# Two weight chunks in one DMA with rows of 16 KB in the ring stage of a hybrid block

## The chip, the cores and the metric

The kernel runs on 1 core of one Trainium2 chip. The metric is the device time of one execution in microseconds (us), median of the runs shown. Everything is computed in float32, but for a small bias product in bfloat16 pieces.

## What is computed

One layer over 256 latent tokens of width 1024 (and 256 context tokens): adaLN-modulated norm, one input projection, gated linear attention and a Hyena long convolution side by side, a gated sum, an output projection, and then a mixture of experts. The change is in the experts, which are, cut to what matters:

```python
def moe(h, w_router, b_router, w_up, b_up, w_down, b_down):
    top_val, top_idx = lax.top_k(logits, TOP_K)          # 4 of 32
    gates = ...
    for e in range(N_EXPERTS):
        u = t @ w_up[e] + b_up[e]                        # 1024 -> 2048
        glu = jnp.minimum(u[:, 0::2], SWIGLU_LIMIT)
        lin = jnp.clip(u[:, 1::2], -SWIGLU_LIMIT, SWIGLU_LIMIT)
        a = glu * jax.nn.sigmoid(SWIGLU_ALPHA * glu) * (lin + 1.0)
        out = out + gates[:, e:e + 1] * (a @ w_down[e] + b_down[e])   # 1024 -> 1024
```

The weights of one expert are 12 MiB, those of all 32 are 384 MiB, each read once from memory.

## The kernel before, in words

The program has a mixer part (the first third of the span) and a ring stage, in which the experts run. SP (SyncE) issues nearly all loads; TensorE does the products; VectorE and ScalarE the activations between.

An expert's weights are 12 chunks of 1 MiB, each [128 rows, 2048 float32], so 8 KB a row. Chunks 0 to 7 are the up-projection (one for each 128 of its 1024 inputs), 8 to 11 the down-projection. In memory (`wexp`, shape [32, 12, 128, 2048]) one chunk is contiguous.

The ring in SBUF has 18 places of one chunk. `place(e, c)` gives chunk c of expert e its place: chunks go in groups of 6, and three groups fill the ring, so a group takes the places of the group three before it, 18 chunks earlier. `turn_of(e, c)` says how often the place has been filled before.

The tokens routed to an expert are worked on in items of up to 32 tokens. An expert with several items runs the up-projection for each in turn over the same eight chunks, then the down-projection for each. Experts run in an order set by the router's counts (`order`, `bounds`, `lasts`), which seats heavy and light ones alternately. 51 items come out in this run.

SP's program of the stage (L305 to L389): the first 18 chunks are fetched while the mixer part still runs, one by one, as SBUF comes free (L341 to L364). Then `group(e, g, owner, place_e)` (L369) fetches six chunks at a time. For each it waits until TensorE has used the chunk that lies in the place for the last time (`up_used`, counted up at L854 after each up chunk, or `down_used`, after each down chunk at L889; `last` is the last item of the expert that owned the place), and issues the DMA in `chunk` (L336). The fetch of a chunk raises the semaphore of its place: `place_loaded(s)` gives a semaphore for each of the 18 places, eight of which it shares with the mixer part's own ring of units of 1 MiB (`wmix`), with their earlier count as an offset.

```python
                for n in range(GROUP):
                    c = GROUP * g + n
                    freed = GROUP * (1 - g) + n
                    if freed < KT:
                        sp.wait_ge(sem("up_used"), KT * last + (freed + 1))
                    else:
                        sp.wait_ge(sem("down_used"), 4 * last + (freed - KT + 1))
                    chunk(e, c, place(place_e, c))
```

TensorE's program of the stage: `weights(c, m, s)` waits for the semaphore of the chunk's place and returns its columns. `up` (L854) does four products over 512 columns per chunk, `down` (L889) eight over 256 columns; each is recorded as two matmuls by the profile, so that x8 of L854 is one up chunk, x64 all eight, and x16 of L889 one down chunk. Between up and down of an item lie the gather of the next item's rows (L789, L796), the bias (L802), the wait for the activation and its transposes (L868), and between items of the down-projection the scatter of results (L809) and transposes (L898).

Of the kernel before, what the change touches and what calls it, by code (L numbers as in the profile page):

```python
# [26 lines left out]
P = 128  # L27
# [10 lines left out]
E = 32  # L38
# [34 lines left out]
RING, GROUP, CHUNKS = 18, 6, 12  # L73


def place(e, c):

    return GROUP * ((2 * e + 1 + c // GROUP) % 3) + c % GROUP


def turn_of(e, c):

    return (2 * e + 1 + c // GROUP + 2) // 3
# [22 lines left out]
def build_program(nc, vecs, cons, xt, zt, hw, hw4, window, wmix, wr, wgk, wrouter, brouter,  # L106
                  wexp, bup, bdown, out):
    with ExitStack() as ctx:
        made = {}

        def sem(name):
            if name not in made:
                made[name] = ctx.enter_context(nc.semaphore(name))
            return made[name]
# [10 lines left out]
        chunks = mem[:, (REGIONS + 9 - RING) * 2048:(REGIONS + 9) * 2048]  # L125
# [21 lines left out]
            assert PLACE[at:at + n] == list(range(r, r + n))  # L147
            return regions[:, at:at + n, :].rearrange("p r n -> p (r n)")

        def place_loaded(s):  # L150


            j = s - 9
            if 0 <= j < 8:
                return sem(f"ring_loaded{j}"), 8 + (j < 4)
            return sem(f"chunk_loaded{s}"), 0

        def routed(step):
            return ROUTE.index(step) + 1
# [138 lines left out]
        def _(sp):  # L298
# [32 lines left out]

            def chunk(e, c, where):

                src = wexp[e, c] if isinstance(e, int) else wexp[bass.ds(e, 1), c].rearrange(
                    "a p n -> (a p) n")
                sp.dma_start(chunks[:, where * 2048:where * 2048 + 2048],  # L336
                             src).then_inc(place_loaded(where)[0], 16)

            sp.wait_ge(sem("z_mm"), KT)  # L341
            chunk(0, 11, place(0, 11))
            for c in range(7, 11):
                sp.wait_ge(sem("unit_done"), 4 * 15 + c - 6)
                chunk(0, c, place(0, c))
            sp.wait_ge(sem("act_ready"), HEADS)
            for c in range(3):
                chunk(0, c, place(0, c))
# [16 lines left out]
            def expert_at(q):  # L365

                return sp.value_load(order[0:1, bass.ds(q, 1)], min_val=0, max_val=E - 1)

            def group(e, g, owner, place_e):  # L369


                last = sp.value_load(lasts[0:1, owner:owner + 1] if isinstance(owner, int) else
                                     lasts[0:1, bass.ds(owner, 1)], min_val=0, max_val=MAXI - 2)
                for n in range(GROUP):
                    c = GROUP * g + n
                    freed = GROUP * (1 - g) + n
                    if freed < KT:
                        sp.wait_ge(sem("up_used"), KT * last + (freed + 1))
                    else:
                        sp.wait_ge(sem("down_used"), 4 * last + (freed - KT + 1))  # L380
                    chunk(e, c, place(place_e, c))

            group(1, 1, 0, 1)
            with sp.Fori(0, E - 4, 3) as m:
                for s in range(2, 5):
                    e = expert_at(m + s)
                    group(e, 0, m + (s - 2), s)
                    group(e, 1, m + (s - 1), s)
# [6 lines left out]
        def _(pe):  # L395
# [97 lines left out]
            for n in range(8):  # L493
                t, c = n // 4, (n % 4) // 2 + 2 * (n % 2)
# [5 lines left out]
                g, at = 64 * (n % 2), n % 4 // 2 * 512  # L500
# [34 lines left out]
            for k in range(KT):  # L535

                g = k % 3
# [303 lines left out]

            def weights(c, m, s):

                loaded_sem, before = place_loaded(place(s, c))
                pe.wait_ge(loaded_sem, 32 * m + 16 * (before + turn_of(s, c)))
                return chunks[:, place(s, c) * 2048:place(s, c) * 2048 + 2048]

            def up(i, first, m, s):

                pe.wait_ge(sem("xe_ready"), i + 1)  # L850
                for k in range(KT):
                    w = weights(k, m, s)
                    for q in range(4):
                        last = mm(bank[0][32 * q:32 * q + 32, :], xe[:, k % 2, k // 2, :],  # L854
                                  w[:, q * 512:q * 512 + 512], start=False, stop=(k == KT - 1))
                    last.then_inc(sem("up_used"), 1)
                pe.wait_ge(sem("xrow_ready"), i + 2)
                pe.wait_ge(sem("y_ready"), first + 1)
                pe.wait_ge(sem("pick_ready"), i + 3)
                turn_rows(half(2, 1))  # L860
                rows()
                pe.wait_ge(sem("glu_ready"), i + 1)
                pe.wait_ge(sem("lin_ready"), i + 1)
                pe.wait_ge(sem("bsel_ready"), i + 2)
                bias()
                pe.wait_ge(sem("a_ready"), i + 1)
                for b in range(2):
                    last = pe.transpose(bank[1][:, b * P:b * P + P], am[:, b * P:b * P + P], ident)  # L868
                last.then_inc(sem("turned"), 1)
# [8 lines left out]
            def down(i, m, s):  # L878


                pe.wait_ge(sem("y_ready"), i + 1)
                pe.wait_ge(sem("back_ready"), i + 1)
                scatter()
                pe.wait_ge(sem("aT_ready"), i + 1)
                for u in range(4):
                    w = weights(8 + u, m, s)
                    for a in range(2):
                        for q in range(4):
                            last = mm(bank[2][32 * q:32 * q + 32, 0:256], aT[:, a, u, :],  # L889
                                      w[:, a * D + q * 256:a * D + q * 256 + 256],  # L890
                                      start=(u == a == 0), stop=(u == 3 and a == 1))
                    last.then_inc(sem("down_used"), 1)
                    if u == 0 and not (isinstance(m, int) and 3 * m + s + 2 > E):
                        load_edge(m, s + 2)
                    if u == 1:
                        pe.wait_ge(sem("spread_ready"), i + 1)
                        for t in range(TT):
                            last = pe.transpose(bank[1][:, 256 + t * P:][:, 0:P], spread[:, t, :], ident)  # L898
                        last.then_inc(sem("spread_turned"), 1)
                pe.wait_ge(sem("back_ready"), i + 2)  # L900
# [27 lines left out]
            n = pe.value_load(bounds[0:1, E:E + 1], min_val=E, max_val=MAXI - 1)  # L928
# [893 lines left out]
```

## Time and profile before

| | |
|---|---|
| three runs, us | 1461.9, 1463.96, 1465.2; median 1463.96 |
| the profiled execution, us | 1465.3 |
| its span, first to last instruction, us | 1463.5 |
| mean granted TensorE clock | 0.938 |
| TensorE matmuls busy | 1304.0 us, 89% |
| VectorE, ScalarE, GpSimd busy | 360.3, 264.0, 24.6 us |
| bytes moved by DMA, mean rate | 482.50 MB, 330 GB/s |
| fetches of `wexp` | 384 of 1024 KB |

The numbers of the sections below are from one profiled execution, whose own time stands beside its span. "L336" is line 336 of the kernel before. Times in a timeline are microseconds from the start of the span. SPq is SP's queue of instructions. "DMA share" is the mean busy share of the 16 DMA engines; records of overlapping packets let it go a little above 1. "DMA to landing" runs from the issue of a transfer to the arrival of all of it. PEclk is the granted TensorE clock, 1.00 the higher level (2.4 GHz).

### The profile page before, as it was taken

The page shows a single profiled execution, that of the slowest core. Times are in us where ns is not written, and L with a number is a line of the kernel's source. Part 1 is how long each engine was busy: PE and PEld are TensorE (multiplying, and loading weights), DVE is VectorE, ACT ScalarE, POOL GpSimd, SP SyncE. Part 2 cuts the span into 40 slices and gives each one's busy share as a digit, 9 for nine tenths or more (in the row PEclk, how much of TensorE's full clock was granted, in tenths as well). Part 3 has the DMA queues.
Part 4 walks back from the last instruction along what each step waited for, and adds up shares of the span by engine and source line. Part 5 has one row for each costly group of instructions (what it writes and reads, how often), then busy time and mean ns, then how long its engine had stood idle before and what let it go on. Part 6 is the DMA issues. An engine that isn't in the chain of part 4 may idle for free.

```text
span 1463.5 us, 29673 instructions
## 1 busy us (share of the span) xinstructions
PE 1304.0 (89%) x11340; PEld 674.6 (46%) x11341; DVE 360.3 (25%) x992; ACT 264.0 (18%) x470; POOL 24.6 (2%) x17
## 2 busy tenths in 40 slices
PE   7999999999999999977877788797989979979985
PEld 2888787878888434321222133232323324313332
DVE  6300335821112322211111112121122212212223
ACT  3001932111100321211110111111112111111211
POOL 2000000000030000000000000000000000000000
PEclk9999999999999899987878889898999999979998
DMA  9812435445457579999999999999999999998896
GB/s 368 331 64 87 153 147 217 178 161 185 134 183 286 196 320 385 422 422 421 422 422 422 423 421 422 422 422 421 421 422 421 422 422 421 422 422 356 339 421 245
DMA packets 69142, 482.50 MB, mean 330 GB/s; under 512 B 7692, under 2 KB 9197, under 8 KB 11150
## 3 DMA queue, kind: packets, MB, share of 16 engines
q1 hardware_dynamic: 68300, 479.28, 80.4%
q10 hardware_dynamic: 674, 2.37, 0.5%
q8 instruction: 32, 0.52, 0.1%
q0 software_dynamic: 128, 0.26, 0.1%
q14 instruction: 8, 0.07, 0.0%
HBM read 480.83 MB, written 1.05 MB: 329 GB/s over the span
## 4 chain that ended last, share of the span: by engine, by line
PE 56%; DMA 18%; SPq 13%; DVE 6%; issue 3%; ACT 3%; DVEq 0%
DMA mem<-in_wexp 16%; PE bank L422 16%; PE bank L854 15%; SPq L336 12%; PE bank L889 9%; PE bank L432 5%; PE bank L809 3%; DMA mem<-in_wmix 2%; PE bank L868 1%; DVE mem L1624 1%; DVE mem L1628 1%; DVE mem L1619 1%; PE bank L898 1%; ACT L1012 1%; PE bank L789 1%
## 5 line engine op out<-in xcount | busy, mean ns | idle before, releaser
L854 PE MATMUL bank<-mem 128*32 128x512 f32 x3264 | 434.3, 668 | 94.0 <-DMA mem<-in_wexp 91.3
L422 PE MATMUL bank<-mem 128*128 128x256 f32 x1280 | 281.0, 380 | 0.2 <-DVE mem L1250 0.2
L854 PEld LDWEIGHTS bank<-mem 128*32 128x32 f32 x3264 | 97.9, 115 | 395.4 <-DMA mem<-in_wexp 222.3
L422 PEld LDWEIGHTS bank<-mem 128*128 128x128 f32 x1280 | 242.0, 190 | 38.8 <-issue 6.9
L889 PE MATMUL bank<-mem 128*32 128x256 f32 x3264 | 203.9, 385 | 13.3 <-DMA mem<-in_wexp 13.0
L1618 DVE TENSOR_SCALAR mem<-bank 128x256 f32<-128x256 f32 x51 | 21.7, 425 | 488.5 <-PE bank L854 488.5
L889 PEld LDWEIGHTS bank<-mem 128*32 128x32 f32 x3264 | 90.9, 109 | 103.7 <-issue 42.4
L1150 ACT ACTIVATE mem<-mem 128x256 f32<-128x256 f32 x51 | 21.3, 417 | 440.4 <-DVE mem L1618 440.4
L1150 ACT ACT_TABLE_LOAD x51 | 65.4, 1283 | 44.4 <-issue 44.1
L809 PE MATMUL bank<-mem 32*128 32x256 f32 x832 | 59.6, 399 | 12.9 <-ACT mem L1157 10.1
L432 PE MATMUL bank<-mem 128*128 128x256 f32 x320 | 69.7, 379 | 0.0
L1590 DVE TENSOR_SCALAR mem<-mem,kcx 128x128 f32<-128x128 f32 x104 | 31.4, 344 | 147.0 <-PE bank L898 147.0
L432 PEld LDWEIGHTS bank<-mem 128*128 128x128 f32 x320 | 60.7, 190 | 9.1 <-issue 0.8
L789 PE MATMUL bank<-mem,kcx 128*32 128x256 f32 x848 | 62.6, 417 | 0.0
L1155 ACT ACTIVATE mem<-bank 128x256 f32<-128x256 f32 x51 | 19.5, 383 | 198.0 <-PE bank L898 198.0
L809 PEld LDWEIGHTS bank<-mem 32*128 32x128 f32 x832 | 39.1, 184 | 29.6 <-ACT mem L1157 19.7
L1157 ACT ACTIVATE mem<-bank 128x256 f32<-128x256 f32 x51 | 19.5, 383 | 93.5 <-PE bank L889 93.5
L1583 DVE TENSOR_SCALAR kcx<-mem,kcx 128x32 f32<-128x32 f32 x104 | 20.1, 239 | 60.7 <-issue 58.7
L868 PE MATMUL bank<-mem 128*128 128x128 f32 x102 | 22.8, 306 | 13.0 <-DVE mem L1628 13.0
L796 PEld LDWEIGHTS bank<-mem,kcx 128*128 128x128 f32 x104 | 11.1, 148 | 49.1 <-issue 49.1
L789 PEld LDWEIGHTS bank<-mem,kcx 128*32 128x32 f32 x848 | 23.5, 115 | 20.7 <-issue 12.7
L1315 DVE SCALAR_TENSOR_TENSOR mem<-bank,vec,mem 128x252 f32<-128x252 f32 x48 | 20.7, 475 | 38.6 <-ACT mem L1087 38.1
(289 smaller groups left out, 778.9 us busy)
## 6 DMA issues: line engine op xcount, KB each, us to landing
mem<-in_wexp SPq DMA_DIRECT2D x384, 1024.0 KB, 25.8
mem<-in_wmix SPq DMA_DIRECT2D x68, 1024.0 KB, 7.4
mem<-in_xt SPq DMA_DIRECT2D x4, 512.0 KB, 5.6
mem<-in_window SPq DMA_DIRECT2D x1, 1024.0 KB, 9.6
out_t<-mem SPq DMA_DIRECT2D x8, 128.0 KB, 1.8
mem<-in_cons ACTq DMA_DIRECT2D x1, 769.5 KB, 12.5
mem<-in_bup ACTq DMA_DIRECT2D x3, 256.0 KB, 7.8
mem<-in_hw SPq DMA_DIRECT2D x1, 512.0 KB, 7.8
```

The costliest lines, as they stand in the source:

```text
L336: sp.dma_start(chunks[:, where * 2048:where * 2048 + 2048], src).then_inc(place_loaded(where)[0], 16)
L422: last = mm(half(j, m), w[:, k, m * P:m * P + P], rhs[:, k, :], start=(k == 0), stop=(k == KT - 1))
L432: last = mm(half(b, t), lhs[:, k, t * P:t * P + P], w[:, k, :], start=(k == 0), stop=(k == KT - 1))
L789: last = mm(bank[3][32 * q:32 * q + 32, 0:256], pick[:, t, :], tok[:, t, q * 256:q * 256 + 256], start=(t == 0), stop=(t == TT - 1))
L809: last = mm(half(4 + q, b), ysb[32 * q:32 * q + 32, b * P:b * P + P], back[32 * q:32 * q + 32, :], start=False, stop=False, skip_group_che ...
L854: last = mm(bank[0][32 * q:32 * q + 32, :], xe[:, k % 2, k // 2, :], w[:, q * 512:q * 512 + 512], start=False, stop=(k == KT - 1))
L868: last = pe.transpose(bank[1][:, b * P:b * P + P], am[:, b * P:b * P + P], ident)
L889: last = mm(bank[2][32 * q:32 * q + 32, 0:256], aT[:, a, u, :], w[:, a * D + q * 256:a * D + q * 256 + 256], start=(u == a == 0), stop=(u ...
L1150: act_fn(sg, glu, ACT.Sigmoid, scale=ALPHA).then_inc(sem("sg_ready"), 1)
L1315: ins = ve.scalar_tensor_tensor(out=acc[:, :, a:a + 63], in0=src[:, :, b:b + 63], scalar=V("cw", 24 * tap + base + c), in1=acc[:, :, a:a + ...
L1590: ins = ve.tensor_scalar(spread[:, t, :], slots, posI[:, t, bass.ds(i, 1)], gateI[:, t, bass.ds(i, 1)], ALU.is_equal, ALU.mult)
L1618: ve.tensor_scalar(glu, half(0, 0), LIMIT, None, ALU.min).then_inc(sem("glu_ready"), 1)
```

## The change

The array of expert weights is laid out anew on the host: chunks 2p and 2p + 1 of an expert lie together row by row, as [32, 6, 128, 4096], so that a row of 16 KB holds a row of the even chunk and then one of the odd. In the ring the two chunks have neighbouring places, so a row of both is contiguous there too. `pair` fetches both with one DMA of 2 MiB and raises one semaphore per pair of places, `pair_loaded(where)`, by 16. SP waits until the second chunk of the pair in those places has been used. `chunk` stays for the first 18 chunks: it fetches half of each row (8 KB at a pitch of 16 KB) and raises the pair's semaphore by 16 as well, so that two of them make 32; later turns add 16 each. TensorE waits for the pair at even chunks alone.

```diff
--- before.py
+++ after.py
@@ -147,13 +147,8 @@
             assert PLACE[at:at + n] == list(range(r, r + n))
             return regions[:, at:at + n, :].rearrange("p r n -> p (r n)")
 
-        def place_loaded(s):
-
-
-            j = s - 9
-            if 0 <= j < 8:
-                return sem(f"ring_loaded{j}"), 8 + (j < 4)
-            return sem(f"chunk_loaded{s}"), 0
+        def pair_loaded(where):
+            return sem(f"pair_loaded{where // 2}")
 
         def routed(step):
             return ROUTE.index(step) + 1
@@ -331,12 +326,16 @@
 
             def chunk(e, c, where):
 
-                src = wexp[e, c] if isinstance(e, int) else wexp[bass.ds(e, 1), c].rearrange(
+                at = c % 2 * 2048
+                sp.dma_start(chunks[:, where * 2048:where * 2048 + 2048],
+                             wexp[e, c // 2, :, at:at + 2048]).then_inc(pair_loaded(where), 16)
+
+            def pair(e, c, where):
+
+                src = wexp[e, c // 2] if isinstance(e, int) else wexp[bass.ds(e, 1), c // 2].rearrange(
                     "a p n -> (a p) n")
-                sp.dma_start(chunks[:, where * 2048:where * 2048 + 2048],
-                             src).then_inc(place_loaded(where)[0], 16)
-
-
+                sp.dma_start(chunks[:, where * 2048:where * 2048 + 4096],
+                             src).then_inc(pair_loaded(where), 16)
 
             sp.wait_ge(sem("z_mm"), KT)
             chunk(0, 11, place(0, 11))
@@ -371,14 +370,14 @@
 
                 last = sp.value_load(lasts[0:1, owner:owner + 1] if isinstance(owner, int) else
                                      lasts[0:1, bass.ds(owner, 1)], min_val=0, max_val=MAXI - 2)
-                for n in range(GROUP):
+                for n in range(0, GROUP, 2):
                     c = GROUP * g + n
-                    freed = GROUP * (1 - g) + n
+                    freed = GROUP * (1 - g) + n + 1
                     if freed < KT:
                         sp.wait_ge(sem("up_used"), KT * last + (freed + 1))
                     else:
                         sp.wait_ge(sem("down_used"), 4 * last + (freed - KT + 1))
-                    chunk(e, c, place(place_e, c))
+                    pair(e, c, place(place_e, c))
 
             group(1, 1, 0, 1)
             with sp.Fori(0, E - 4, 3) as m:
@@ -841,8 +840,8 @@
 
             def weights(c, m, s):
 
-                loaded_sem, before = place_loaded(place(s, c))
-                pe.wait_ge(loaded_sem, 32 * m + 16 * (before + turn_of(s, c)))
+                if c % 2 == 0:
+                    pe.wait_ge(pair_loaded(place(s, c)), 32 * m + 16 * (1 + turn_of(s, c)))
                 return chunks[:, place(s, c) * 2048:place(s, c) * 2048 + 2048]
 
             def up(i, first, m, s):
@@ -1808,7 +1807,7 @@
         "vecs": vecs, "cons": con, "xt": xt, "zt": z, "hw": hw, "hw4": np.concatenate(np.split(a["hy_f_w4"], 2, 1), 0), "window": window,
         "wmix": wmix, "wr": w_in[:, 3072:3104].reshape(KT, P, 32).transpose(1, 0, 2), "wgk": wgk,
         "wrouter": a["w_router"].reshape(KT, P, E).transpose(1, 0, 2), "brouter": a["b_router"][None],
-        "wexp": np.concatenate([wup, wdown], 1), "bup": bup, "bdown": a["b_down"],
+        "wexp": np.concatenate([wup, wdown], 1).reshape(E, 6, 2, P, 2048).transpose(0, 1, 3, 2, 4).reshape(E, 6, P, 4096), "bup": bup, "bdown": a["b_down"],
     }
     nc = bacc.Bacc("TRN2", target_bir_lowering=False, num_devices=1, dynamic_dma_scratch_size=8192)
     sent, args = {}, []
```

SP's queue, in the loop over experts: the first three of the six fetches of chunks 0 to 5 of an expert (`group(e, 0, ...)`), before. An ISA row with a wait is the wait for the place; 128x2048 is one chunk.

```order
L378 ISA
L336 ISA [waits up_used]
L336 DMA mem<-in_wexp 128x2048
L378 REGISTER_ALU
L336 ISA [waits up_used]
L336 DMA mem<-in_wexp 128x2048
L380 ISA
L336 ISA [waits down_used]
L336 DMA mem<-in_wexp 128x2048
```

The same place in the changed kernel, all three fetches (there the DMA is at L337):

```order
L377 ISA
L337 ISA [waits up_used]
L337 DMA mem<-in_wexp 128x4096
L379 ISA
L337 ISA [waits down_used]
L337 DMA mem<-in_wexp 128x4096
L379 REGISTER_ALU
L337 ISA [waits down_used]
L337 DMA mem<-in_wexp 128x4096
```

Six waits and six DMAs have become three of each; the first fetch of a group now stands behind the use of two chunks.

TensorE, the end of the down-projection of the second expert in the loop (chunks 9, 10 and 11; L898 are transposes), before:

```order
L889 MATMUL bank<-mem 32x256 [waits ring_loaded0]
L889 MATMUL bank<-mem 32x256 x7
L898 MATMUL bank<-mem 128x128 [waits spread_ready]
L898 MATMUL bank<-mem 128x128
L889 MATMUL bank<-mem 32x256 [waits ring_loaded1]
L889 MATMUL bank<-mem 32x256 x7
L889 MATMUL bank<-mem 32x256 [waits ring_loaded2]
L889 MATMUL bank<-mem 32x256 x7
```

Its whole down-projection in the changed kernel:

```order
L888 MATMUL bank<-mem 32x256 [waits pair_loaded4]
L888 MATMUL bank<-mem 32x256 x7
L874 ISA
L874 TENSOR_LOAD mem
L874 ISA x2
L888 MATMUL bank<-mem 32x256 x8
L897 MATMUL bank<-mem 128x128 [waits spread_ready]
L897 MATMUL bank<-mem 128x128
L888 MATMUL bank<-mem 32x256 [waits pair_loaded5]
L888 MATMUL bank<-mem 32x256 x15
```

The order of the work is the same; the wait for chunk 11 has moved ahead of chunk 10, and that for chunk 9 ahead of chunk 8 (pair_loaded4 are the places 8 and 9, pair_loaded5 the places 10 and 11).

## Rows read from the trace of the kernel before

**Rows 1.** Page, part 2: GB/s in 40 equal slices of the span, 36.6 us each.
```profile
GB/s 368 331 64 87 153 147 217 178 161 185 134 183 286 196 320 385 422 422 421 422 422 422 423 421 422 422 422 421 421 422 421 422 422 421 422 422 356 339 421 245
```

**Rows 2.** Windows by engine: the fed stretch, then the first 16 us.
```profile
core 0: us, PE busy (x) PEld busy (x) DVE busy (x) ACT busy (x) POOL busy (x), PEclk, DMA share, GB/s
573.00:1326.00 753.00, 636.82 (x6542) 218.06 (x6534) 145.03 (x464) 111.27 (x193) 0.00 (x0) 0.89 1.01 422
5.00:6.00 1.00, 0.00 (x0) 0.00 (x0) 0.90 (x4) 0.68 (x1) 0.00 (x0) 1.00 1.00 346
6.00:7.00 1.00, 0.00 (x0) 0.00 (x0) 0.93 (x3) 0.00 (x0) 0.00 (x0) 1.00 1.08 412
7.00:8.00 1.00, 0.33 (x1) 0.28 (x2) 0.07 (x1) 0.89 (x3) 0.00 (x0) 1.00 0.82 299
8.00:9.00 1.00, 1.00 (x4) 0.19 (x4) 0.21 (x1) 1.00 (x3) 0.00 (x0) 1.00 1.02 391
9.00:10.00 1.00, 1.00 (x6) 0.36 (x4) 0.90 (x4) 0.65 (x2) 0.00 (x0) 1.00 1.04 371
10.00:11.00 1.00, 1.00 (x6) 0.00 (x0) 0.93 (x3) 0.00 (x0) 0.00 (x0) 1.00 1.06 418
11.00:16.00 5.00, 4.29 (x18) 1.18 (x18) 2.69 (x10) 3.61 (x8) 0.00 (x0) 1.00 1.04 427
```

**Rows 3.** TensorE in time, 1300 to 1364 us; in brackets the idle time before and its releaser.
```profile
1302.89 1.07 PE L854 MATMUL bank<-mem 128*32 128x512 f32 x8 [0.91 <-DMA mem<-in_wexp]
1305.38 1.94 PE L854 MATMUL bank<-mem 128*32 128x512 f32 x8 [1.42 <-DMA mem<-in_wexp]
...
1330.22 7.07 PE L854 MATMUL bank<-mem 128*32 128x512 f32 x64
...
1358.10 1.97 PE L889 MATMUL bank<-mem 128*32 128x256 f32 x32
```

**Rows 4.** Issues of L336 from 570 to 1304 us.
```profile
L336 SPq DMA_DIRECT2D mem<-in_wexp x304: 332/1900/3892, 570.3 to 1303.3; - x152
```

**Rows 5.** Issues of L336 from 1331 to 1340 us, and their time to landing.
```profile
L336 SPq DMA_DIRECT2D mem<-in_wexp x8: 332/333/336, 1331.5 to 1338.6; - x8
...
DMA to landing us min/median/max: 4.9/10.5/15.1
```

**Rows 6.** Issues of L336 from 1359 to 1425 us.
```profile
L336 SPq DMA_DIRECT2D mem<-in_wexp x34: 332/333/4295, 1359.4 to 1420.7; - x34
```

**Rows 7.** Windows at the points where the queue ran empty.
```profile
570.00:571.00 1.00, 1.00 (x21) 0.43 (x17) 0.00 (x0) 0.00 (x0) 0.00 (x0) 1.00 0.08 33
...
1330.00:1332.00 2.00, 1.88 (x21) 0.61 (x24) 0.81 (x3) 0.92 (x1) 0.00 (x0) 1.00 0.00 0
...
1353.00:1360.00 7.00, 6.50 (x106) 3.15 (x99) 0.90 (x3) 0.77 (x2) 0.00 (x0) 1.00 0.00 0
```

**Rows 8.** Page: the line of DMA packets under part 2, and a line of part 6.
```profile
DMA packets 69142, 482.50 MB, mean 330 GB/s; under 512 B 7692, under 2 KB 9197, under 8 KB 11150
...
mem<-in_wexp SPq DMA_DIRECT2D x384, 1024.0 KB, 25.8
```

**Rows 9.** Issues of L336 from 1070 to 1110 us, time to landing.
```profile
DMA to landing us min/median/max: 8.5/14.1/21.5
```

**Rows 10.** TensorE in time around 569 us.
```profile
569.06 1.96 PE L889 MATMUL bank<-mem 128*32 128x256 f32 x32
```

**Rows 11.** TensorE in time from 1434 us to the end.
```profile
1437.64 1.61 PE L854 MATMUL bank<-mem 128*32 128x512 f32 x8 [1.42 <-DMA mem<-in_wexp]
...
1443.39 1.93 PE L889 MATMUL bank<-mem 128*32 128x256 f32 x32
...
1445.63 1.07 PE L889 MATMUL bank<-mem 128*32 128x256 f32 x16
1447.55 1.07 PE L889 MATMUL bank<-mem 128*32 128x256 f32 x16 [0.85 <-DMA mem<-in_wexp]
```

**Rows 12.** The chain that ended last, from 1420 us.
```profile
1420.65 26.85 DMA mem<-in_wexp
```

## The prediction

> **What bounds the kernel now.** I read the page's slices first, to find the stages in which the DMA engines set the pace. From the sixteenth slice on the traffic stands at 420 to 423 GB/s, with two dips, to 356 and 339 GB/s, and a last slice that holds the tail [rows 1]. One window over the long flat part, 573 to 1326 us, gives the same: 422 GB/s, a DMA share of 1.01, while TensorE is busy 637 of 753 us at a mean granted clock of 0.89 [rows 2]. A chunk of 1 MiB is 1,048,576 bytes, so the stream brings one every 1,048,576 / 422,000 = 2.485 us. TensorE's timeline confirms it: at 1302.89 and 1305.38 us it starts a chunk after waiting for in_wexp, 2.49 us apart [rows 3]. So in this stretch the stream is the bound, and TensorE waits.
>
> The fetches of the stage fall into three runs, each fed without a gap: 304 from 570.3 us to 1303.3 us, 8 from 1331.5 us, 34 from 1359.4 us to 1420.7 us [rows 4 to 6]. Between the runs all 18 places are full of weights still in use, and the engines move next to nothing: 33 GB/s at 570 to 571 us, 0 at 1330 to 1332 and 0 at 1353 to 1360 us [rows 7]. There TensorE bounds: it runs an expert with four items, whose last pass over the first eight chunks starts at 1330.22 us and whose last down-projection starts at 1358.10 us [rows 3].
>
> **The chain that I price** is therefore: a restart of the stream at 570 us; 294 chunks at the stream's pace until the last up chunk of the four-item expert has landed at 1305.38 us (the 304 less the ten that follow it before the gap: four for its own down-projection and six of the next expert); TensorE's work until 1359 us; a second restart; 34 chunks at the stream's pace; and what follows the last landing. The chain of waits has that last landing at its end, from 1420.65 us over 26.85 us [rows 12]. The 8 chunks between are hidden by TensorE's work.
>
> **1. The row length: 2.485 us per chunk becomes about 2.449.** The page counts 69,142 packets, of which 69,142 - 11,150 = 57,992 have 8 KB or more [rows 8]. The 384 chunks and 68 mixer units of 128 rows each are 57,856, so a row of 8 KB is one packet today. With rows of 16 KB each of 16 engines gets 4 packets per MiB in place of 8. No row shows a packet of 16 KB, so I bound what that saves. Below: nothing, if the engines are held by bytes alone. The window from 11 to 16 us speaks for that, since there rows of mostly 4 KB pass at 427 GB/s, from two queues [rows 2]. Above: at 5 to 11 us most of what moves is x in rows of 2 KB. The six windows average (346 + 412 + 299 + 391 + 371 + 418) / 6 = 373 GB/s at shares near 1 [rows 2]. That is 23.3 KB/us per engine, 88 ns for a packet of 2 KB, 351 ns for four. One packet of 8 KB takes 2.485 us / 8 = 311 ns, so three more packets cost about 41 ns, 13.6 ns each, and halving the packets saves 4 x 13.6 = 55 ns per chunk. The window at 7 to 8 us has a share of only 0.82, so some of this is start-up. Without it the mean is 387.6 GB/s, 84.5 ns for 2 KB, 338 ns for four, 9.1 ns per packet, and 36 ns per chunk. I take 36 ns, since it comes from full windows alone. The stream would then run at 1,048,576 / 2.449 = 428 GB/s.
>
> The Trainium skill (DMA: Bandwidth & Descriptors, iDMA fabric) gives 408.7 GB/s for a load stream of 1 MiB per DMA with rows of 4 KiB. Against this trace's 422 at 8 KB that is 81 ns for eight packets, so by it the saving would be an estimated 40 ns.
>
> On the path: (294 + 34) x 0.036 = **-11.8 us**.
>
> **2. A pair's place comes free only with its second chunk.** SP fetches into a pair when both chunks have been used; it waits on the same counters, one step further, and nothing is queued behind it but the next fetch. While the stream runs full this costs nothing: what hides it is the backlog, since a fetch lands 25.8 us after its issue in the median [rows 8] and 4.9 us after with an empty queue [rows 5]. At the two restarts on the path nothing hides it. One chunk of a down-projection is half of the x32 rows: 1.96 / 2 = 0.98 us at 569 us and 1.97 / 2 = 0.98 us at 1358 us [rows 10, 3]. **+2.0 us**. The smallest backlog inside the 304 is in the stretch 1070 to 1110 us, where one fetch landed 8.5 us after issue [rows 9]. That leaves 8.5 - 4.9 = 3.6 us. The later free (0.9), the later start after item 3 (up to 1.9) and 39 us of faster stream (0.6) take 3.4 us of it, so the queue should just not run dry; if it does, the price is below 1 us.
>
> **3. TensorE waits for both chunks of a pair.** The pair lands when its second chunk would have landed. TensorE then does both, where before only the second was left. In the fed stretch that is idle time moved about: two chunks of work in each 4.9 us. It counts where TensorE takes over as the bound. At 1305.38 us the last chunk took 1.94 us against 1.07 at 1302.89 [rows 3]: the one at the lower of TensorE's two clock levels (1.2 GHz), the other at the higher (2.4 GHz). I take one more chunk at the slower value: **+1.9 us**. At the end, before, chunk 10 ran from 1445.63 us while 11 was on its way, and 11 took 1.07 us from 1447.55 [rows 11]. Now both follow the landing: **+1.0 us**. The same at the last up pair (landing at 1437.64 us) is hidden. TensorE is up to 2 x 1.94 - 1.61 = 2.3 us later there, its first down chunks go from 1443.39 to 1445.7 us, take 1.9, and with the 0.4 us between are done some 0.4 us after the last landing at most.
>
> **4. Instructions.** Chunks 19 to 384 are 366 and go in 183 pairs, so 183 DMAs and as many waits leave SP's queue; TensorE keeps 6 of the 12 weight waits per item. An unblocked issue takes 0.33 us [rows 5] where a pair lasts 4.9 us in the stream, so SP isn't a bound before or after. I cost both at nothing; if that cover were gone, two issues of 0.33 us would be the price per pair, and they get fewer. The first 18 chunks are still fetched one by one. That their landings are now awaited in pairs lies ahead of 570 us, where TensorE waits for no weights, and costs nothing unless the last of them is late by more than a whole first expert.
>
> **Sum.** -11.8 + 2.0 + 1.9 + 1.0 = **-6.9 us** against the profiled execution's own 1465.3 us (span 1463.5). That execution is 1.3 us above the median of the three runs, 1463.96, to which I apply the difference: **1457.1 us**.
>
> **The rivals.**
> *A. No faster stream (0.19).* A packet's fixed cost is hidden in the engines, or a 16 KB row is cut into two packets again, so that the change doesn't do what it says. For it: 427 GB/s at 11 to 16 us with shorter rows. Against it: 373 to 388 GB/s at 5 to 11 us. Then only items 2 and 3 are left: +4.9 us, **1468.9**, slower. It decides once the saving per chunk is below 4.9 / 328 = 0.015 us.
> *B. Half of it (0.15).* Between no saving and mine: 328 x 0.018 = 5.9 us gained, 4.9 lost: **1463.0**, no difference. The Trainium skill (DMA: Bandwidth & Descriptors, Bandwidth) has one DMA of 16 MB at 425 GB/s as the most it shows; taken as a ceiling, by it the sum would be an estimated 5.9 us gained, this case.
> *C. The whole 55 ns (0.12).* 328 x 0.055 = 18.0 gained, 4.9 lost: -13.1 us, **1450.9**.
> *D. Longer rows stream worse (0.06).* The 128 rows of a DMA then start 16 KB apart in memory and not 8 KB. No row bears on it, for or against. One per cent of rate costs 328 x 0.025 = 8.2 us, so with item 2 and 3 about **1477**.
> My forecast, a saving of 27 to 45 ns per chunk, has 0.48; its own range is 1454 to 1460.
>
> **How the numbers follow.** A measurement of this kernel can tell about 0.2%, 2.9 us. Faster by more are my case, C and a small part of B: 0.61. Within: most of B and a little of A: 0.14. Slower: A and D: 0.25. The range leaves out D and the outer parts of C and A: 1450.5 to 1469.5.
>
> **What would show it.** In the profile of the changed kernel: GB/s in the flat slices at 428 for my case, 422 for A, 425 for B, 431 for C; the packets of 8 KB and more down from 57,992 by about 183 x 128 = 23,400; TensorE's waits for in_wexp in the fed stretch some 4.9 us apart, with x16 rows of matmuls; a restart of the stream 1 us later after each gap; one x32 row of the down-projection after the last landing. I'm wrong in step 1 if the rate stays, in step 2 if new empty windows appear near 1105 or 1222 us, in step 3 if the four-item expert's second pass doesn't start earlier by about 10.6 - 1.0 - 1.9 = 7.7 us.

## The result, and the profile after

| | before | changed | ratio, 95% interval |
|---|---|---|---|
| median, us (5 runs each) | 1463.73 | 1456.69 | 0.9945 [0.9934, 0.9956] |
| profiled execution, its own time, us | 1465.3 | 1456.8 | |
| its span, us | 1463.5 | 1455.0 | |
| mean granted TensorE clock | 0.938 | 0.949 | |

The changed kernel is faster, by 7.0 us in the medians (forecast 6.9) and by 8.5 us between the two profiled executions. Beside other kernels on another occasion (e9 below) it came out at 0.9938 [0.9924, 0.9952]. The intervals overlap from 7.0 to 9.7 us, and the gain is somewhere there.

The page of the changed kernel, GB/s in 40 slices and the line of packets:

```profile
GB/s 368 332 68 87 143 146 210 199 145 182 140 192 267 200 347 327 430 428 429 428 429 428 429 428 428 428 429 428 427 427 423 427 431 427 429 428 337 352 426 232
DMA packets 42790, 482.49 MB, mean 332 GB/s; under 512 B 4764, under 2 KB 6269, under 8 KB 8222
```

Against [rows 1] the flat slices have gone from 420 to 423 to mostly 427 to 430. Against [rows 8] the packets of 8 KB or more have gone from 57,992 to 42,790 - 8,222 = 34,568, which is 23,424 fewer: 183 pairs of 128 rows, to the packet. So a row of 16 KB travels as one packet, and the same bytes pass faster (422 to 428 GB/s).

Windows of the changed kernel: the fed stretch, a dip in it, and the two empty places around the four-item expert:

```profile
573.00:1300.00 727.00, 597.55 (x6400) 221.82 (x6396) 139.89 (x448) 107.37 (x188) 0.00 (x0) 0.92 1.01 428
1100.00:1102.00 2.00, 2.00 (x36) 1.10 (x34) 0.32 (x2) 0.38 (x1) 0.00 (x0) 1.00 0.98 418
1102.00:1104.00 2.00, 2.00 (x36) 0.91 (x28) 0.28 (x2) 0.38 (x1) 0.00 (x0) 1.00 0.96 328
1320.00:1322.00 2.00, 1.73 (x14) 0.63 (x18) 1.25 (x5) 1.40 (x2) 0.00 (x0) 1.00 0.00 0
1345.00:1351.00 6.00, 5.50 (x88) 2.87 (x90) 0.90 (x3) 0.79 (x3) 0.00 (x0) 1.00 0.00 0
```

The first row answers to the first of [rows 2], the last two to [rows 7]. The 328 GB/s at 1102 us is the place where the backlog was smallest before [rows 9]: there the queue now just touches bottom, for about (426 - 328) / 426 x 2 = 0.5 us.

TensorE in time in the changed kernel: the last up pairs ahead of the takeover, the passes after it, and the end. L853 and L888 are what L854 and L889 were; x16 of L853 and x32 of L888 are a pair.

```profile
1291.02 3.64 PE L853 MATMUL bank<-mem 128*32 128x512 f32 x16 [1.26 <-DMA mem<-in_wexp]
1295.91 3.39 PE L853 MATMUL bank<-mem 128*32 128x512 f32 x16 [1.25 <-DMA mem<-in_wexp]
...
1301.74 7.07 PE L853 MATMUL bank<-mem 128*32 128x512 f32 x64
...
1311.22 7.07 PE L853 MATMUL bank<-mem 128*32 128x512 f32 x64
...
1348.63 1.94 PE L888 MATMUL bank<-mem 128*32 128x256 f32 x32
...
1438.16 1.93 PE L888 MATMUL bank<-mem 128*32 128x256 f32 x32 [0.55 <-DMA mem<-in_wexp]
```

Pairs land 1295.91 - 1291.02 = 4.89 us apart, 2.445 us per chunk. One x32 row is left behind the last landing, where [rows 11] had one x16. These rows and those of before give the chain in pieces. The stage did not start at the same time in the two executions: the two-chunk row at 569.06 us [rows 10] lies at 569.85 us in the changed one. That belongs to the mixer part: the row lies between 568.4 and 569.9 us in all twelve profiles, with single chunks and with pairs. From there, in us:

| piece | before | changed | difference | forecast |
|---|---|---|---|---|
| start to the row at 569 us | 569.06 | 569.85 | +0.8 | 0 |
| from it to the takeover's landing | 736.32 | 726.06 | -10.3 | -10.6 + 1.0 |
| from there to the third pass | 15.35 | 15.31 | 0.0 | +1.9 |
| third pass to the last down row | 37.37 | 37.41 | 0.0 | 0 |
| from there to the final landing | 89.45 | 89.53 | +0.1 | -1.2 + 1.0 |
| final landing to the end | 15.95 | 16.84 | +0.9 | +1.0 |

(The second and third pass before:

```profile
1310.77 7.52 PE L854 MATMUL bank<-mem 128*32 128x512 f32 x64
...
1320.73 7.08 PE L854 MATMUL bank<-mem 128*32 128x512 f32 x64
```

The second is in the piece because its clock had not settled. "The last down row" is the first x32 row of the last item's down-projection, 1358.10 and 1348.63 us.) The pieces sum to -8.5 us, the difference of the spans.

### The profile page after: what moved, and what is told of

It is laid out like the page before. It is cut to its first block, busy times and chain, and to the rows that moved or that the text cites. A ratio compares the mean times of both kernels' runs of the same rounds, so it can differ in the third digit from the quotient of the medians.

```text
span 1455.0 us, 28866 instructions
## 1 busy us (share of the span) xinstructions
PE 1281.8 (88%) x11340; PEld 685.5 (47%) x11341; DVE 360.2 (25%) x992; ACT 264.4 (18%) x470; POOL 24.7 (2%) x17
## 2 busy tenths in 40 slices
DMA packets 42790, 482.49 MB, mean 332 GB/s; under 512 B 4764, under 2 KB 6269, under 8 KB 8222
## 4 chain that ended last, share of the span: by engine, by line
PE 61%; DMA 27%; DVE 6%; ACT 3%; issue 2%; SPq 1%; DVEq 0%
DMA mem<-in_wexp 26%; PE bank L853 18%; PE bank L421 16%; PE bank L888 10%; PE bank L431 5%; PE bank L808 3%; DMA mem<-in_wmix 1%; PE bank L867 1%; DVE mem L1623 1%; DVE mem L1627 1%; DVE mem L1618 1%; PE bank L897 1%; PE bank L453 1%; ACT L1011 1%; ACT mem L1156 1%
## 5 line engine op out<-in xcount | busy, mean ns | idle before, releaser
L853 PE MATMUL bank<-mem 128*32 128x512 f32 x3264 | 415.9, 657 | 115.9 <-DMA mem<-in_wexp 113.1
L853 PEld LDWEIGHTS bank<-mem 128*32 128x32 f32 x3264 | 104.9, 116 | 389.8 <-issue 217.5
L888 PE MATMUL bank<-mem 128*32 128x256 f32 x3264 | 200.5, 383 | 7.4 <-DMA mem<-in_wexp 7.1
L888 PEld LDWEIGHTS bank<-mem 128*32 128x32 f32 x3264 | 94.7, 109 | 91.7 <-issue 40.4
L867 PE MATMUL bank<-mem 128*128 128x128 f32 x102 | 22.3, 300 | 12.6 <-DVE mem L1627 12.4
```

## The experiments

Between the two profiles a chunk gained about 37 ns, which is four packets or half a DMA. Theory P was that the gain is a fixed price per packet of about 9.4 ns, so that the row length decides; rival D that it is a price per DMA, about 75 ns, so that the number of DMAs does. (This D is not the prediction's rival D, by which longer rows stream worse.) Beside them stood the price of the pair's coarser grain.

**e1: one DMA for a pair, rows of 8 KB.** Everything of the change but the row length; the host's layout is that of before again.

```diff
...
-                src = wexp[e, c // 2] if isinstance(e, int) else wexp[bass.ds(e, 1), c // 2].rearrange(
-                    "a p n -> (a p) n")
-                sp.dma_start(chunks[:, where * 2048:where * 2048 + 4096],
-                             src).then_inc(pair_loaded(where), 16)
+                src = wexp[e, c:c + 2] if isinstance(e, int) else wexp[bass.ds(e, 1), c:c + 2].rearrange(
+                    "a c p n -> (a c) p n")
+                sp.dma_start(chunks[:, where * 2048:where * 2048 + 4096].rearrange("p (c n) -> p c n", c=2),
+                             src.rearrange("c p n -> p c n")).then_inc(pair_loaded(where), 16)
...
```

> The changed kernel, but the pair is fetched from the old layout: one DMA of 2 MiB whose source rows are 8 KB. Theory P (a fixed price per packet of about 9.4 ns, so the length of the row decides): back to 128 x 2 packets of 8 KB per pair, the flat stretch at 422 GB/s, and the time is that of before plus the price of the pair's granularity, 3 to 5 us: 1467 to 1469 us. Rival D (a fixed price of about 75 ns per DMA, so the number of DMAs decides): 428 GB/s, 1456 to 1458 us.

Measured: 1467.35 us, ratio to before 1.0024 [1.0013, 1.0034]. Windows of e1:

```profile
600.00:1300.00 700.00, 562.23 (x6052) 210.35 (x6044) 132.32 (x423) 100.61 (x177) 0.00 (x0) 0.93 1.01 422
```

P holds and D falls: the same 183 DMAs of 2 MiB run at 422 GB/s once their rows are 8 KB again. e1 also splits the change in two. The grain costs +0.24%, 3.5 us [1.9, 5.0], where the forecast had 4.9; the row length gives 1.0024 to 0.9945, 11.6 us (9 to 14 by the two intervals), where it had 11.8.

**e2: two DMAs of 1 MiB for a pair, rows of 16 KB, 64 partitions each.**

```diff
-                sp.dma_start(chunks[:, where * 2048:where * 2048 + 4096],
-                             src).then_inc(pair_loaded(where), 16)
+                for h in (0, 64):
+                    sp.dma_start(chunks[h:h + 64, where * 2048:where * 2048 + 4096],
+                                 src[h:h + 64]).then_inc(pair_loaded(where), 16)
...
-                    pe.wait_ge(pair_loaded(place(s, c)), 32 * m + 16 * (1 + turn_of(s, c)))
+                    pe.wait_ge(pair_loaded(place(s, c)), 64 * m + 32 * turn_of(s, c))
```

> The changed kernel, but each pair is fetched by two DMAs of 1 MiB, each 64 partitions with rows of 16 KB. Theory P: 428 GB/s and 1456 to 1458 us, as changed. Rival D: 422 GB/s and 1467 to 1469 us.

Measured: 2330.54 us, ratio 1.5919 [1.5899, 1.5940]. Neither expectation. Windows of e2:

```profile
700.00:2200.00 1500.00, 793.13 (x6938) 257.88 (x6930) 153.94 (x492) 115.55 (x204) 0.00 (x0) 0.72 1.01 214
```

The stream ran at half its rate, 214 GB/s, with the DMA engines just as busy (1.01). It says nothing on P or D; what it does say, e5 was made to tell.

**e5: as e2, but the even and the odd partitions.**

```diff
-                for h in (0, 64):
-                    sp.dma_start(chunks[h:h + 64, where * 2048:where * 2048 + 4096],
-                                 src[h:h + 64]).then_inc(pair_loaded(where), 16)
+                for h in (0, 1):
+                    sp.dma_start(chunks[h::2, where * 2048:where * 2048 + 4096],
+                                 src[h::2]).then_inc(pair_loaded(where), 16)
```

> As e2 (two DMAs of 1 MiB with rows of 16 KB for each pair), but one takes the even partitions and the other the odd ones, so that each spans the whole height of SBUF. If e2's 213 GB/s came from writing one half of the partitions at a time, this one is free of it, and tells P from D: theory P (price per packet) 428 GB/s and 1456 to 1458 us; rival D (price per DMA) 422 GB/s and 1467 to 1469 us. If e2's rate came from 64 rows per DMA as such, 213 GB/s again and some 2330 us.

Measured: 1455.72 us, ratio 0.9941 [0.9926, 0.9955]. Windows of e5:

```profile
600.00:1300.00 700.00, 564.19 (x6111) 211.11 (x6103) 134.16 (x429) 101.50 (x180) 0.00 (x0) 0.93 1.01 428
```

384 DMAs of 1 MiB with rows of 16 KB reach the full 428 GB/s. So the number and the size of DMAs do nothing here. And e2's half rate did not come from 64 rows per DMA. What e5 changes is which partitions a DMA writes and, with them, which rows of memory it reads. That e2 reads 1 MiB in one piece is not the cause either, since the kernel before does so at 422 GB/s; what is left is that it writes one half of the partitions at a time. By the Trainium skill (DMA: Bandwidth & Descriptors, The descriptor swizzle) partitions 0 to 63 lie behind eight of the sixteen SBUF ports. The Trainium skill (DMA: Bandwidth & Descriptors, Where 436 GB/s comes from) puts the total of the sixteen at 435 GB/s. Half of that is an estimated 218, and e2's 214 agrees.

**e3: rows of 4 KB in the kernel before.**

```diff
-                    "a p n -> (a p) n")
-                sp.dma_start(chunks[:, where * 2048:where * 2048 + 2048],
-                             src).then_inc(place_loaded(where)[0], 16)
+                    "a h p n -> (a h) p n")
+                sp.dma_start(chunks[:, where * 2048:where * 2048 + 2048].rearrange("p (h n) -> p h n", h=2),
+                             src.rearrange("h p n -> p h n")).then_inc(place_loaded(where)[0], 16)
...
-        "wexp": np.concatenate([wup, wdown], 1), "bup": bup, "bdown": a["b_down"],
+        "wexp": np.concatenate([wup, wdown], 1).reshape(E, 12, P, 2, 1024).transpose(0, 1, 3, 2, 4), "bup": bup, "bdown": a["b_down"],
```

> The kernel before, but each chunk of 1 MiB in rows of 4 KB (two source rows per partition). Theory P: eight more packets per engine and chunk, 2.485 + 8 x 0.0094 = 2.560 us per chunk, 410 GB/s, and 328 x 0.075 = 24.6 us more: about 1488 us. Rival D, or a ceiling of the rate near 422 that has nothing to do with packets: 422 GB/s, 1464 us.

Measured: 1487.42 us, ratio 1.0161 [1.0146, 1.0176], 23.6 us more than before. Windows of e3:

```profile
600.00:1300.00 700.00, 576.60 (x5954) 196.51 (x5950) 130.66 (x418) 98.47 (x174) 0.00 (x0) 0.89 1.03 410
```

Both the rate and the time are P's.

**e4: three chunks in one DMA, rows of 24 KB.**

```diff
-            return sem(f"pair_loaded{where // 2}")
+            return sem(f"pair_loaded{where // 3}")
...
-                for n in range(0, GROUP, 2):
+                for n in range(0, GROUP, 3):
...
-                    freed = GROUP * (1 - g) + n + 1
+                    freed = GROUP * (1 - g) + n + 2
...
-                if c % 2 == 0:
-                    pe.wait_ge(pair_loaded(place(s, c)), 32 * m + 16 * (1 + turn_of(s, c)))
+                if c % 3 == 0:
+                    pe.wait_ge(pair_loaded(place(s, c)), 32 * m + 16 * (2 + turn_of(s, c)))
...
```

> The change taken one step further: three chunks in one DMA of 3 MiB with rows of 24 KB, one semaphore for three. Theory P: 2.667 packets per engine and chunk, 2.410 + 2.667 x 0.0094 = 2.435 us, 430.6 GB/s; 328 x 0.050 = 16.4 us gained against before, less the granularity: the restart comes two chunks later (2 x 1.96 us), the tail is two chunks longer (2.0 us), and up to 3 us where TensorE takes over as the bound, 6 to 9 in all: 1454 to 1458 us, no better than pairs within 0.2%. Rival (a ceiling of 428 GB/s is reached): 428, so 1458 to 1461 us.

Measured: 1474.61 us, ratio 1.0071 [1.0058, 1.0084], 17 to 21 us above what was expected. Windows of e4, then the same stretches of the changed kernel:

```profile
600.00:1080.00 480.00, 379.27 (x3853) 136.50 (x3850) 86.25 (x276) 65.30 (x115) 0.00 (x0) 0.89 1.00 431
1080.00:1120.00 40.00, 38.14 (x485) 16.43 (x488) 9.49 (x31) 6.69 (x13) 0.00 (x0) 1.00 0.87 360
1220.00:1240.00 20.00, 19.12 (x252) 8.41 (x252) 4.66 (x15) 3.62 (x7) 0.00 (x0) 1.00 0.82 339
1320.00:1380.00 60.00, 56.97 (x714) 24.01 (x710) 15.54 (x49) 10.88 (x21) 0.00 (x0) 1.00 0.69 285
```
```profile
600.00:1080.00 480.00, 372.98 (x3857) 134.52 (x3853) 85.43 (x273) 64.83 (x113) 0.00 (x0) 0.90 1.01 428
1080.00:1120.00 40.00, 38.25 (x500) 17.06 (x496) 9.31 (x30) 6.05 (x14) 0.00 (x0) 1.00 1.00 421
1220.00:1240.00 20.00, 19.63 (x230) 7.55 (x225) 4.14 (x14) 4.52 (x7) 0.00 (x0) 1.00 1.00 427
1320.00:1380.00 60.00, 57.09 (x708) 24.27 (x712) 14.30 (x47) 11.49 (x21) 0.00 (x0) 1.00 0.82 337
```

The price per packet goes on (431 GB/s), but the grain no longer fits in the backlog. Where the forecast found 3.6 us of it and pairs use it up, triples overdraw it: the queue stands empty near 1100 and 1230 us. In time at 431 GB/s that is (1 - 360/431) x 40 + (1 - 339/431) x 20 = 6.6 + 4.3 = 10.9 us idle, against 0.7 us in the changed kernel at its 428.

What e4 lost on the path is read from its pieces, as in the table above. The landing of the last up chunks of the four-item expert and the first row of its last down-projection in e4:

```profile
1308.31 2.90 PE L853 MATMUL bank<-mem 128*32 128x512 f32 x16 [2.21 <-DMA mem<-in_wexp]
...
1360.65 1.98 PE L888 MATMUL bank<-mem 128*32 128x256 f32 x32
```

From e4's row at 569.83 us, the one that stands at 569.85 in the changed kernel, to this landing are 738.5 us, against 726.1 in the changed kernel: 12.4 us more, most of them the two gaps. From that landing to the row at 1360.65 us are 52.3 us, against 52.7. From there to the end are 1473.4 - 1360.65 = 112.8 us, against 1455.0 - 1348.63 = 106.4: 6.4 us more. The queue is empty for longer between the fetches around the four-item expert as well (last row), but TensorE bounds there, so this idle time is no price by itself. The 6.4 us were not taken apart. The expectation had counted the two restarts, the tail and the takeover, and not the two new gaps.

**e6: SP waits for the pair's second chunk, all else as before.**

```diff
-                    freed = GROUP * (1 - g) + n
+                    freed = GROUP * (1 - g) + n // 2 * 2 + 1
```

> The kernel before, but SP waits for the use of the pair's second chunk ahead of both fetches; DMAs, rows and semaphores are those of before. Theory: the stream restarts one chunk of the down-projection later at two places on the path, 2 x 0.98: 2.0 us more, 1466.0 us. Rival: the backlog hides the restarts, and e1's 3.3 us lie in TensorE's waits: 1464 us.

Measured: 1464.94 us, ratio 1.0009 [0.9998, 1.0019]: by times alone inconclusive. The trace of e6 tells the two restarts apart. TensorE in time in e6; the row at 1305.22 us is the landing of the four-item expert's last up chunk:

```profile
568.73 1.96 PE L889 MATMUL bank<-mem 128*32 128x256 f32 x32
...
634.16 1.06 PE L854 MATMUL bank<-mem 128*32 128x512 f32 x8 [0.97 <-DMA mem<-in_wexp]
...
1305.22 1.93 PE L854 MATMUL bank<-mem 128*32 128x512 f32 x8 [0.55 <-DMA mem<-in_wexp]
...
1357.67 1.97 PE L889 MATMUL bank<-mem 128*32 128x256 f32 x32
...
1447.99 1.07 PE L889 MATMUL bank<-mem 128*32 128x256 f32 x16 [1.39 <-DMA mem<-in_wexp]
```

And, for the row at 634.16 us, the landing of the same chunk in the kernel before:

```profile
633.76 1.07 PE L854 MATMUL bank<-mem 128*32 128x512 f32 x8 [0.43 <-DMA mem<-in_wexp]
```

First restart: from the row at 569 us to this landing 65.43 us in e6, 64.70 before [rows 10], 0.7 us later. Second: from the last down row to the final landing 90.32 us in e6 and 1447.55 - 1358.10 = 89.45 us before [rows 3, 11], 0.9 us later. The forecast had 0.98 for each. Both are there; the first is smaller, and it is not kept: at the takeover's landing e6 is 1305.22 - 568.73 = 736.49 us from its row, against 736.32 before, only 0.2 us later. Two executions' streams differ by 0.5 us over 270 chunks, so the first restart's price on the path is not resolved.

**e7: TensorE waits for both chunks, all else as before.**

```diff
-                loaded_sem, before = place_loaded(place(s, c))
-                pe.wait_ge(loaded_sem, 32 * m + 16 * (before + turn_of(s, c)))
+                for d in (c, c + 1) if c % 2 == 0 else ():
+                    loaded_sem, before = place_loaded(place(s, d))
+                    pe.wait_ge(loaded_sem, 32 * m + 16 * (before + turn_of(s, d)))
```

> The kernel before, but TensorE waits for both chunks of a pair at the even one; SP, DMAs and rows are those of before. As the prediction had it: 1.0 us at the end and 1.9 us where the four-item expert takes over, 2.9 us more, 1466.9 us. As the changed kernel's trace has it, where the clock was up by then: the end alone, 1.0 us (to 1.3, what e1 leaves beside 2.0): 1465.1 us.

Measured: 1466.61 us, ratio 1.0015 [1.0007, 1.0024], so 1.0 to 3.5 us: the interval holds both numbers, and the medians differ by 2.5 us (1466.61 - 1464.11), nearer to the prediction's 2.9 than to 1.0. Its profiled execution, at 1465.06 us, is the fastest of its 11, and has the landing of the last up pair at 1305.17 us and the third pass at 1319.22 us: 14.05 us, where before had 15.35. The tail from the final landing is 16.73 us there, 0.8 more than before. So the tail is shown. The other 1.9 us are not there in this execution; what makes the median 1.5 us slower than it stays open.

**e8 and e10: the changed kernel with the last pair split,** and **e9: the changed kernel again,** beside e10. The split fetches the last expert's chunks 10 and 11 by `chunk`-like DMAs of 1 MiB; SP's loop has its last round written out for it.

```diff
+                    if tail and n == 4:
+                        for c, seen in ((10, freed - 1), (11, freed)):
+                            sp.wait_ge(sem("up_used"), KT * last + (seen + 1))
...
+                            sp.dma_start(chunks[:, where * 2048:where * 2048 + 2048],
+                                         wexp[bass.ds(e, 1), 5, :, at:at + 2048].rearrange(
+                                             "a p n -> (a p) n")).then_inc(sem(f"tail{c}"), 16)
...
-                if c % 2 == 0:
+                if isinstance(m, int) and 3 * m + s == E - 1 and c >= 10:
+                    pe.wait_ge(sem(f"tail{c}"), 16)
+                elif c % 2 == 0:
```

> The changed kernel, but the last two chunks of the last expert come as two DMAs of 1 MiB (rows of 8 KB) with a semaphore each, so that only one chunk of down-projection is left behind the last landing. Expected 0.98 us less by TensorE, 0.07 us more by four more packets: 0.9 us less than the changed kernel, 1455.8 us. If the pair's wait costs nothing at the end, 1456.7 us.

> The changed kernel once more, beside e10 on one chip, so that the two can be set side by side, and for a second profile of it: if its second pass of the four-item expert again starts 5.8 us (and not 7.3) after the landing of its last up pair, the missing 1.9 us of the prediction's third step are no accident of one execution. Time 1456 to 1458 us.

> e8 once more, beside the changed kernel on one chip. By the work behind the last landing it is 0.9 us faster than that, 0.06%, which is below what the intervals can tell; by e8's own median it was 2 us faster. In the profile, 15.9 us from the start of the last down chunk to the end, against 16.8.

Measured: e8 1454.63 us, ratio 0.9935 [0.9922, 0.9948]; e9 1454.35 us, 0.9938 [0.9924, 0.9952]; e10 1454.13 us, 0.9934 [0.9923, 0.9946]. Side by side the split brings 0.2 us, which can't be told from none. The end of e8, then of e9:

```profile
1432.55 1.93 PE L904 MATMUL bank<-mem 128*32 128x256 f32 x32
1434.41 0.44 PE L913 MATMUL bank<-mem 128*128 128x128 f32 x2
1434.78 1.93 PE L904 MATMUL bank<-mem 128*32 128x256 f32 x32
```
```profile
1431.91 1.93 PE L888 MATMUL bank<-mem 128*32 128x256 f32 x32
1435.07 1.93 PE L888 MATMUL bank<-mem 128*32 128x256 f32 x32 [0.85 <-DMA mem<-in_wexp]
```

In e8 nothing waits for a DMA at the end: TensorE comes to chunk 10 at 1434.78 us straight from its transposes, since the wait for the last up pair has made it late, and does both chunks without a wait. From there to the end are 1451.6 - 1434.78 = 16.8 us, as with the unsplit pair (16.8 in e9), so that nothing was gained. The expected 15.9 us, from the start of chunk 11 alone, say nothing on it, as that work is the same in every case. A split of the last pair alone is hidden behind the last up pair.

e9's takeover, TensorE in time:

```profile
1289.52 3.53 PE L853 MATMUL bank<-mem 128*32 128x512 f32 x16 [2.97 <-DMA mem<-in_wexp]
1294.41 1.92 PE L853 MATMUL bank<-mem 128*32 128x512 f32 x16 [1.36 <-DMA mem<-in_wexp]
...
1298.81 7.07 PE L853 MATMUL bank<-mem 128*32 128x512 f32 x64 [0.17 <-issue]
1308.30 7.07 PE L853 MATMUL bank<-mem 128*32 128x512 f32 x64
```

The second pass starts 4.40 us after the landing here, not 5.8: the expectation's number missed, in the direction away from the forecast, and so did its time (1454.35 for 1456 to 1458 us). The same pair takes 3.39 us in one execution and 1.92 in the other.

## Why the prediction came out as it did

**The bound and the chain** held. The fed runs are the same in number: 304 fetches became 152, the gaps lie at the same places of the work, and the last landing still stands ahead of the tail.

**Step 1, the row length,** held in mechanism and in size. Forecast 36 ns per chunk and 428 GB/s; measured 428 GB/s, landings 2.445 us apart per chunk, and 11.6 us (9 to 14) between e1 and the changed kernel for the forecast 11.8. e3 shows the same price on the other side: 2.557 us per chunk at 410 GB/s, eight packets for 73 ns, 9.1 ns each, just what the full windows of [rows 2] gave. That it is the same figure is partly luck: those windows lie between 346 and 418 GB/s, and without the one at 5 to 6 us as well their mean is 398 GB/s, which gives 6.2 ns per packet and 25 ns per chunk. In all runs the length of a row and the number of packets change together, so what in a packet or a row costs the 9 ns is not shown.

The reading against it, 427 GB/s with shorter rows at 11 to 16 us "from two queues", was misread. The trace of before has these lines for that window:

```profile
DMA packets 455, 2.14 MB, mean 427 GB/s; under 512 B 33, under 2 KB 33, under 8 KB 355
## 3 DMA queue, kind: packets, MB, share of 16 engines
q1 hardware_dynamic: 455, 2.14, 104.0%
```

All of it is in one queue, and 100 packets have 8 KB, which is 0.82 of the 2.14 MB. At e3's rate for the short rows and that of before for the long ones these bytes take 1.32 / 0.410 + 0.82 / 0.422 = 5.2 us where the window has 5.0: a difference of 3% in a short window, and no case against a price per packet.

**Step 2, the later free,** held in kind: 0.7 + 0.9 us at the restarts by e6's trace for the forecast 2.0, of which 0.2 + 0.9 are left at the landings that count. The backlog near 1105 us was used up as reckoned, to a dip worth 0.5 us.

**Step 3 is where a term failed.** The 1.9 us at the takeover did not come: in the piece table it is 0.0, and in e9 the third pass follows the landing by 1308.30 - 1294.41 = 13.9 us, 1.5 us less than before. The prediction's own sign says so too: the second pass was to start 7.7 us earlier and starts 1310.77 - 1301.74 = 9.0 us earlier. I had priced the extra chunk at the lower clock and left all that follows it as it was. The rows show why that is no safe sum. The pair did take 3.39 us for the 1.94 of one chunk, 1.5 us more. But before, the lower clock lasted beyond the landing: gather, bias and transposes took 3.45 us and the second pass 7.52, against 2.44 and 7.07 with the pair.

From the landing to the third pass the profiles give two groups. Where the work at the landing ran at the lower clock, all or most of it: 15.4 before and 15.0 in e6 with single chunks; 15.3 in the changed kernel, 15.2 in e1 and 15.5 in e5 with pairs. Where it ran at the higher clock: 13.0 in e3 with single chunks, 13.9 in e8, e9 and e10 and 14.1 in e7 with pairs. The rows of e3, 1340.10 - 1327.12 = 13.0 us:

```profile
1327.12 1.06 PE L854 MATMUL bank<-mem 128*32 128x512 f32 x8 [0.84 <-DMA mem<-in_wexp]
...
1340.10 7.07 PE L854 MATMUL bank<-mem 128*32 128x512 f32 x64
```

So at like clocks the pair costs about 0.1 us at the lower level and 0.9, one chunk, at the higher, never 1.9; and the clock at that moment moves the piece by more than the pair does. What decides in which level it stands stays open. One thing the change does to it is on record: in e7, which makes TensorE wait for pairs and changes nothing else, the mean granted clock is 0.949 to 0.962 in its 11 executions, against 0.929 to 0.946 in the 23 of the kernel before beside it. In e6, which delays SP alone, it is 0.935 to 0.943.

The 1.0 us at the tail came (0.9), for the reason given: the row at 1438.16 us waits 0.55 us for its DMA. The delay from the last up pair, which I had called hidden, lies close behind, as e8 shows: with the wait for the last pair gone, its two chunks start at 1434.78 us, against 1435.07 in e9.

**The sum.** -6.9 us forecast, -7.0 in the medians, so the agreement flatters it. Without the 1.9 us the steps give -8.8, near the -8.5 between the two profiled executions and inside e9's interval (-7 to -11 us) as well as the first one's (-6.4 to -9.7). Which of -7 and -9 is right, executions that scatter by 1.5 us to either side don't settle.

**The rivals.** A (no faster stream) is what e1 does by hand: it forecast 1468.9, e1 measured 1467.35. B (425 GB/s), C (431) and D (slower than 422) fall with the rate of 428.

## What to carry to other kernels

In a stream like this one, that keeps the DMA engines full with rows of 4 to 24 KB, count packets, not DMAs: read the rate at two row lengths from the trace, and the difference prices a longer row. Then count what the coarser unit takes from the ring's slack: the smallest time to landing in the fed stretch, less that of an empty queue, says how coarse it may get. Here pairs just fitted into 3.6 us; triples ran the queue dry twice, for 10.9 us. And before a term is priced at the lower clock, ask what the change itself does to the clock there.

## What the runs showed of the hardware

Windows from 600 us on give 410 GB/s with rows of 4 KB (e3), 422 with 8 (before, e1), 428 with 16 (changed, e5) and 431 with 24 (e4); with rows of 8 and of 16 KB it is the same whether a DMA moves 1 or 2 MiB.

DMAs that write partitions 0 to 63 and then 64 to 127 ran at 214 GB/s where even and odd partitions ran at 428 (e2, e5).

SP's issue of a fetch in the fed stretch took 1.9 us in the median before [rows 4], and never over 0.34 us in the changed kernel, though up to 41.9 us of transfers, 17 chunks, were then in flight. Issues of L337 in the changed kernel from 570 us to its last:

```profile
L337 SPq DMA_DIRECT2D mem<-in_wexp x152: 332/333/337, 572.0 to 1279.7; - x152
...
DMA to landing us min/median/max: 8.4/29.0/41.9
```

e1, with the same DMAs in rows of 8 KB, was held up again (2.3 us in the median, up to 5.5), and so was e3 (2.2 us in the median). Where SP was held up, the median time to landing in the fed stretch, divided by the time of a chunk, gives what was in flight, an estimate: 10.5 chunks before (26.0 us), 12.2 in e1 (30.4 us), 7.1 in e3 (18.2 us). That is no fixed number of bytes, nor of DMAs (10.5, 6.1, 7.1). In rows it is about 1,340, 1,570 and 1,820, and the changed kernel, never held up, had at most some 1,090. So rows come nearest, but one number of them doesn't fit all three; what the limit is was not tried. It cost nothing in any case, since the stream was full.
